# A hybrid decoder layer: the memory K/V phase moved from the prologue into branch B, and the HGRN tile prologue built one tile ahead

## The chip, the cores and the metric

The kernel runs on the 8 cores of one Trainium2 chip. Each core takes one of the eight prompt sequences (2048 tokens) and 16 of the 128 sample sequences (16 x 8 = 128 tokens), so 2176 rows of width 1024, and all cores run the same program without exchanging anything. The time is that of the slowest core, in microseconds of the device.

## The reference, cut to what matters

One decoder layer: RMS norm, a mixer with three branches that are merged by sigmoid gates, a residual, and a SwiGLU FFN.

```python
mk, mv = _memory_kv(mem, mem_norm_g, w_mem_kv)        # rmsnorm(mem) @ w_mem_kv, 256 x 1024, split in K and V
h = _rmsnorm(x, norm_pre_mix)
z = h @ w_in                                           # ca, cb, hq, hf, hi, hgate, mq, gates
# branch A: u = ca*sigmoid(cb); causal depthwise conv, width 31; LayerNorm; silu; @ w_conv_out
# branch B (HGRN2), in chunks of 32:
b = cumsum(logf); q_dec = q*exp(b); k_inv = k*exp(-b); k_end = k*exp(b_last - b)
scores = where(causal, q_dec @ k_inv.T, 0); o_intra = scores @ v
chunk_kv = k_end.T @ v
for each chunk: o = q_dec @ S;  S = decay * S + chunk_kv
o = rmsnorm(o + o_intra) * silu(hgate);  p_hg = o @ w_hg_out
# branch C: softmax(q @ mk.T / sqrt(128)) @ mv, 4 heads over 256 memory tokens; @ w_mem_out
merged = g0*p_conv + g1*p_hg + g2*p_mem;  out = merged @ w_out
x = x + rmsnorm(out);  x = x + rmsnorm(ffn(rmsnorm(x)))
```

K and V of the prompt's memory are outputs as well, and branch C of the prompt groups reads them.

## The kernel before, in words

**Order of the work.** The program is written as one list of operations. Each engine executes its own operations in the order of that list, and semaphore waits are derived from what each operation reads and writes (tiles, slots and PSUM banks have keys). Nothing reorders: an operation that waits holds up everything behind it on its engine. DMAs are issued by SyncE (activations, states, outputs) and by GpSimd (weights), in list order too, each waiting until its target is free.

**Stages.** After constants comes phase K (lines 488 to 513): the gain row, two memory tiles of 128 rows loaded into PXT buffers 1 and 2, normed and transposed into `memT`; then, for each of the two tiles, the K and the V product (8 matmuls of 512 columns each), a ScalarE copy, a store, and for V a VectorE cast into `Vbp`; then four transposed K products (8 matmuls of 256 columns each) into `KTp`. `memT` lies in arena slot 4 and the K and V weights in slots 0 to 3. Then come four VectorE operations that build the diagonal matrices of the depthwise convolution in slots 4 to 11 (`build_diag`), the loads of the branch A weights into slots 0 to 3, and the norm of the first eight input tiles.

After that the sequence is handled in two halves. A half goes through branch A, B, C and phase D (output projection, residual and, in the first half, the norm of the second half's inputs), in groups of 512 tokens (W = 512; two a half), and in the second half also the sample group with W = 128. The FFN follows at the end.

**Branch B, one group.** TensorE makes for each of 4 heads the f and the q product (8 matmuls each), then the v product for each of 4 tiles (8 each): 96 matmuls. ScalarE applies sigmoid and silu, each time with a table load, and casts v. VectorE then works per head: lower bound, a product scan, decays, q times the scan, a reciprocal (3.3 us), and the two k tensors. The recurrence follows, per tile of 128 tokens: four transposes of `kendT` into bank (1,1), four score products, a masked copy `smt` (the `causp` rows), four broadcasts `kems` (the `crowp` rows), then four chunks with four outer products and four state products on TensorE and three VectorE operations each (decay of `S`, `Sbf`, `S`). Then the norm over each head: squares, products with ones, the product for the output gate, square root and four reciprocals on VectorE; and `gate_pre` with 2, which computes the first two merge gates (16 matmuls) and their sigmoids ahead. `gate_merge` runs over eight column blocks: 4 projection matmuls, 8 gate matmuls (none for the gates made ahead), a sigmoid, and two VectorE operations.

**Scratch.** There are 17 tiles of 2 KB a partition (PGT) and four of 4 KB (PXT, each counted as two). Branch B takes 14 as whole tiles (`pgB`) and the remaining 11 as 22 halves (`hpB`), each list used in first-in first-out order.

## Time and profile before

| | us |
|---|---|
| median of 2 runs | 2527.04 (2526.27 to 2527.81) |
| the profiled execution | 2524.99 |
| its span on the slowest core (core 4) | 2523.4 |
| spans of the 8 cores | 2506.0 to 2523.4 |
| TensorE, VectorE, ScalarE busy | 1502.5, 958.5, 672.8 |

Times in the trace are microseconds from the start of the span. Busy time of an engine is what its instructions took; a wait is idle time in front of an instruction, shown with what ended it ("<-"). Matmuls are pipelined, so a single one shows a longer duration than the pace of a run of them; a run's duration divided by its count is the pace. The granted clock of TensorE is given as a share of 2.4 GHz: 1.00 is 2.4 GHz and 0.50 is 1.2 GHz.

### The profile page before, as it was taken

Reading aid. Unit: us, or ns where it says so; the run is one execution under the profiler, and the core shown is the slowest. Engines: PE = TensorE matmul, PEld = TensorE weight load, DVE = VectorE, ACT = ScalarE, POOL = GpSimd, SP = SyncE. Lnnn points to the kernel's source line nnn. Section 1 sums busy time; section 2 is a strip of 40 time slices with the busy share of each in tenths; the row PEclk is TensorE's granted clock in tenths of the full one; section 3 lists DMA queues with packets and bytes.
Section 4 is the critical chain, followed back from the end, with each engine's and each line's share of the span. In section 5 each row is a group of like instructions: output and inputs, shape, how many; then the busy total and the mean of one; then the engine's idle time right before and its main releaser. Section 6 shows DMA issues by size and latency. Waiting matters only on the chain.

```text
span 2523.4 us, 26078 instructions; the slowest of 8 cores (2506.0 to 2523.4 us)
## 1 busy us (share of the span) xinstructions
PE 1502.5 (60%) x9300; PEld 886.7 (35%) x9384; DVE 958.5 (38%) x1544; ACT 672.8 (27%) x1313; POOL 65.3 (3%) x81
## 2 busy tenths in 40 slices
PE   2379736454553267765465424544427888888886
PEld 1133322222221123343232223223216566666665
DVE  3311485962352212117777642321322222222222
ACT  2321402213322212223131203323213332322332
POOL 1000000000000000000000000000101000000000
PEclk9599857676776688987686756765768899999998
DMA  9304200310152400044000380036896100000000
GB/s 183 69 1 70 47 1 1 51 17 0 17 101 83 117 17 1 8 73 70 1 1 21 42 171 13 1 50 117 142 211 115 42 34 34 9 26 34 34 26 26
DMA packets 102823, 130.99 MB, mean 52 GB/s; under 512 B 12455, under 2 KB 83111, under 8 KB 102697
## 3 DMA queue, kind: packets, MB, share of 16 engines
q0 software_dynamic: 68560, 67.64, 18.6%
q1 hardware_dynamic: 34137, 61.69, 7.5%
q8 instruction: 77, 1.26, 0.2%
q14 instruction: 49, 0.40, 0.1%
HBM read 172.58 MB, written 24.38 MB: 78 GB/s over the span
## 4 chain that ended last, share of the span: by engine, by line
PE 43%; DVE 23%; ACT 11%; DMA 10%; issue 9%; another core or an unknown queue 3%; DVEq 1%; SPq 1%; POOL 0%; ACTq 0%; POOLq 0%
PE Q L335 41%; ACT pgt L299 4%; DVE pgt L319 3%; DVE pxt L308 3%; DVE S L308 3%; DMA arena<-w_down 3%; DVE pgt L316 3%; DVE pgt L308 2%; PE Q L346 2%; ACT L299 2%; DVE Sbf L308 2%; DVE arena L308 2%; ACT pxt L299 2%; DMA pxt<-x_all 2%
## 5 line engine op out<-in xcount | busy, mean ns | idle before, releaser
L299 ACT ACTIVATE pgt<-Q 128x512 f32<-128x512 f32 (+2 forms) x476 | 217.4, 474 | 988.7 <-PE Q L335 984.5
L335 PE MATMUL Q<-arena 128*128 128x512 bf16 (+2 forms) x2113 | 421.1, 356 | 8.2 <-ACT pgt L299 2.6
L335 PE MATMUL Q<-pgt,arena 128*128 128x256 bf16 (+3 forms) x3311 | 371.1, 274 | 70.4 <-ACT pgt L299 47.4
L335 PEld LDWEIGHTS Q<-pgt,arena 128*128 128x128 bf16 x3312 | 314.5, 102 | 121.4 <-issue 78.6
L335 PE MATMUL Q<-arena,pgt 128*128 128x512 bf16 (+1 forms) x1025 | 252.5, 409 | 116.5 <-DVE stat L308 37.7
L335 PEld LDWEIGHTS Q<-arena 128*128 128x128 bf16 x2152 | 202.6, 101 | 217.6 <-issue 18.0
L346 PE MATMUL Q<-identb,pgt 128*128 128x128 bf16 (+1 forms) x458 | 50.7, 273 | 328.6 <-DVE pgt L316 132.0
L308 DVE TENSOR_TENSOR pgt<-pgt,Q 128x256 bf16<-128x256 f32 (+1 forms) x198 | 78.2, 405 | 386.4 <-ACT pgt L299 381.6
L335 PE MATMUL Q<-pxt,arena 128*128 128x512 bf16 (+2 forms) x516 | 129.9, 381 | 156.7 <-DVE pxt L308 72.6
L299 ACT ACT_TABLE_LOAD x125 | 160.4, 1283 | 163.2 <-PE Q L335 94.7
L335 PEld LDWEIGHTS Q<-arena,pgt 128*128 128x128 bf16 (+1 forms) x1048 | 107.9, 105 | 256.9 <-issue 155.6
L346 PEld LDWEIGHTS Q<-identb,pgt 128*128 128x128 bf16 (+1 forms) x458 | 38.5, 124 | 344.5 <-issue 344.0
L335 PEld LDWEIGHTS Q<-pxt,arena 128*128 128x128 bf16 x528 | 50.7, 112 | 224.3 <-issue 201.8
L319 DVE RECIPROCAL pgt<-pgt 128x512 f32<-128x512 f32 (+1 forms) x40 | 112.7, 2848 | 40.3 <-ACT pgt L299 40.3
L335 PE MATMUL Q<-ubuf,arena 128*128 128x512 bf16 (+1 forms) x611 | 118.4, 348 | 8.7 <-DVE ubuf L308 4.9
L308 DVE TENSOR_TENSOR pgt<-Q,pgt 128x512 f32<-128x512 f32 (+1 forms) x82 | 50.2, 612 | 109.5 <-ACT pgt L299 61.6
L308 DVE TENSOR_TENSOR stat<-stat 128x1 f32<-128x1 f32 x70 | 11.0, 157 | 196.2 <-ACT pgt L299 196.0
L335 PEld LDWEIGHTS Q<-ubuf,arena 128*128 128x128 bf16 x620 | 56.4, 97 | 72.7 <-issue 17.3
L299 ACT ACTIVATE pgt<-pxt 128x512 f32<-128x512 f32 x72 | 45.1, 627 | 119.5 <-DMA pxt<-x_all 88.4
L335 PE MATMUL Q<-pgt,ones 128*128 128x512 f32 (+1 forms) x112 | 58.6, 660 | 28.9 <-ACT pgt L299 17.6
L335 PE MATMUL Q<-pxt 128*128 128x128 bf16 x215 | 39.9, 281 | 54.8 <-DVE pxt L308 45.3
L319 DVE RECIPROCAL stat<-stat 128x1 f32<-128x1 f32 (+2 forms) x90 | 15.0, 166 | 124.8 <-ACT stat L299 63.9
(126 smaller groups left out, 1369.3 us busy)
## 6 DMA issues: line engine op xcount, KB each, us to landing
arena<-w_in POOLq DMA_DIRECT2D x26, 1024.0 KB, 16.7
pxt<-x_all SPq DMA_DIRECT2D x34, 512.0 KB, 5.0
x1s<-pxt SPq DMA_DIRECT2D x17, 512.0 KB, 4.7
pxt<-x1s SPq DMA_DIRECT2D x17, 512.0 KB, 4.0
y<-pxt SPq DMA_DIRECT2D x17, 512.0 KB, 2.9
arena<-w_down POOLq DMA_DIRECT2D x11, 512.0 KB, 5.1
arena<-w_gate POOLq DMA_DIRECT2D x5, 1024.0 KB, 31.0
arena<-w_up POOLq DMA_DIRECT2D x5, 1024.0 KB, 39.5
```

The source lines that it names most:

```text
L299: return P.op("act", lambda e: e.activation(out=out, in_=in_, func=func, **kw), reads=reads, writes=writes)
L308: return P.op(eng, lambda e: e.tensor_tensor(out, a, b, op=op), reads=reads, writes=writes)
L316: return P.op("dve", lambda e: e.scalar_tensor_tensor(out, a, s, b, op0=op0, op1=op1), reads=reads, writes=writes)
L319: return P.op("dve", lambda e: e.reciprocal(out, in_), reads=reads, writes=writes)
L335: ins = e.matmul(out_ap, lhsT=l, rhs=r, start=(start and i == 0), stop=(stop and i == n - 1))
L346: ins = e.transpose(o_, i_, ident)
```

## The change

Four things are edited.

1. Phase K is split. `phaseK_front` (gain row, memory loads, norm, transposes) is written at the end of branch A of the first half, and `phaseK_back` (all products, copies, stores, casts) inside branch B's first group, after the v products and ahead of the VectorE work of the heads.
2. `memT` moves to PXT buffer 3, and the K and V weights to slots 14 to 17, which hold two of branch A's gate weights until its last merge. Their loads are written after those of branch B.
3. The recurrence is split into `tile_pre` (transposes, for prompt groups the broadcasts, scores, masked copy) and `tile_chain` (the rest), and `tile_pre` of the next tile is written ahead of `tile_chain` of this one. The broadcasts now stand before the masked copy.
4. Two sets of broadcasts and masks are alive at once, so `pgB` has 12 tiles and `hpB` 26 halves. `gate_pre` in branch B makes 0 gates ahead, where it made 2.

```diff
-            "K_k": (0, w_mem_kv[:, 0:512], 8), "K_v": (2, w_mem_kv[:, 512:1024], 8),
+            "K_k": (14, w_mem_kv[:, 0:512], 8), "K_v": (16, w_mem_kv[:, 512:1024], 8),
...
-        load_gain(gA[:], "gA", 4)
-        wK, wK_keys = wload("K_k")
-        wV, wV_keys = wload("K_v")
         for nm in ("A_co", "A_g0a", "A_g0b"):
             wload(nm)
-        memT = wview(4, 8, 256)
...
+        memT = PXT[:, 3, :].bitcast(BF16).rearrange("p (k t) -> p k t", k=8)
+        memT_keys = pxkeys(3)
+
+        def phaseK_front():
+            load_gain(gB, gB_keys, 4)
+            pgK = FreeList(pg_tiles[0:4])
+            for mt in range(2):
+                norm_tile_to_T(mem[128 * mt:128 * (mt + 1), :], 1 + mt, memT, 128 * mt, memT_keys, gB, gB_keys, pgK, (3, 1))
+
+        def phaseK_back(pool):
+            wK, wK_keys = wget("K_k")
+            wV, wV_keys = wget("K_v")
+            kb4 = [(2, 0), (2, 1), (3, 0), (3, 1)]
+            for mt in range(2):
+                for which, wv, wkeys, odram in ((0, wK, wK_keys, o_mk), (1, wV, wV_keys, o_mv)):
+                    bq = kb4[2 * mt + which]
+                    MM(bank(*bq), [(memT[:, k, 128 * mt:128 * (mt + 1)], wv[:, k, :]) for k in range(8)],
+                       memT_keys + wkeys, bk(*bq))
+                    t = pool.alloc()
+                    ACOPY(t.f, bank(*bq), bk(*bq), t.keys)
+                    DMA("sp", odram[128 * mt:128 * (mt + 1), :], t.f, t.keys, [], ("o", 2 * mt + which))
+                    if which == 1:
+                        VCOPY(Vbp[:, mt, :], t.f, t.keys, [("Vbp", mt)])
+                    pool.free(t)
+            for h in range(4):
+                bq = kb4[h]
+                MM(bank(*bq)[:, 0:256], [(wK[:, k, 128 * h:128 * (h + 1)], memT[:, k, :]) for k in range(8)],
+                   memT_keys + wK_keys, bk(*bq))
+                ACOPY(KTp[:, h, :], bank(*bq)[:, 0:256], bk(*bq), [("KTp", h)])
...
             for nm in ("B_i", "B_hgt", "B_ho", "B_g1a", "B_g1b"):
                 wload(nm)
             if hi == 0:
+                wload("K_k")
+                wload("K_v")
+                phaseK_front()
...
-            pgB = FreeList(all_t[0:14])
-            hpB = FreeList(halves_of(all_t[14:]))
+            pgB = FreeList(all_t[0:12])
+            hpB = FreeList(halves_of(all_t[12:]))
...
                     vbs.append(vb)
+                if hi == 0 and c0 == 0:
+                    phaseK_back(pgB)
                 for h in range(4):
...
+                st_next = tile_pre(0)
+                for tt in range(len(tiles)):
+                    st_cur = st_next
+                    if tt + 1 < len(tiles):
+                        st_next = tile_pre(tt + 1)
+                    tile_chain(tt, st_cur)
...
-                preB = gate_pre(pgB, w_g1a, k_g1a, w_g1b, k_g1b, c0, W, 2, [(0, 0), (0, 1)])
+                preB = gate_pre(pgB, w_g1a, k_g1a, w_g1b, k_g1b, c0, W, 0, [(0, 0), (0, 1)])
```

**VectorE, from branch A's last merge operation to head 0 of branch B.** Before, the first row is the last merge operation and head 0 starts in the next (`omlv,lbv`):

```order
L308 TENSOR_TENSOR arena<-Q,pgt 128x512
L313 TENSOR_SCALAR pgt<-pgt,omlv,lbv 128x512
L783 SCALAR_TENSOR_TENSOR pgt<-startp,pgt 128x512
L305 COPY decs<-pgt 128x16
```

Now (the `stat` rows are the norm of the two memory tiles, `Vbp` the cast of the memory values):

```order
L308 TENSOR_TENSOR arena<-Q,pgt 128x512
L308 TENSOR_TENSOR stat<-stat 128x1
L313 TENSOR_SCALAR stat<-stat 128x1
L319 RECIPROCAL stat<-stat 128x1
L316 SCALAR_TENSOR_TENSOR pgt<-pxt,stat,pgt 128x1024
L308 TENSOR_TENSOR stat<-stat 128x1
L313 TENSOR_SCALAR stat<-stat 128x1
L319 RECIPROCAL stat<-stat 128x1
L316 SCALAR_TENSOR_TENSOR pgt<-pxt,stat,pgt 128x1024
L305 CAST Vbp<-pgt 128x512 x2
L313 TENSOR_SCALAR pgt<-pgt,omlv,lbv 128x512
L795 SCALAR_TENSOR_TENSOR pgt<-startp,pgt 128x512
```

Ten operations more stand between the merge and head 0 (two norms of four, two casts), and the last two of them need the V products.

**TensorE, from branch A's last merge blocks to the recurrence's first transposes.** Before (`arena` x104 is the last gate product and the 96 products of the front):

```order
L335 MATMUL Q<-pxt,arena 128x512 x4
L335 MATMUL Q<-arena 128x512 x104
L346 MATMUL Q<-identb,pxt 128x128 x4
L335 MATMUL Q<-pgt 128x128
L335 MATMUL Q<-pxt 128x128 x3
L335 MATMUL Q<-pxt,pgt 128x128 x4
```

Now (`identb,pgt` x16 are the transposes of the memory tiles, `arena,pxt` x32 the K and V products, `pxt,arena` 128x256 x32 the transposed K):

```order
L335 MATMUL Q<-pxt,arena 128x512 x4
L335 MATMUL Q<-arena 128x512 x8
L346 MATMUL Q<-identb,pgt 128x128 x16
L335 MATMUL Q<-arena 128x512 x96
L335 MATMUL Q<-arena,pxt 128x512 x32
L335 MATMUL Q<-pxt,arena 128x256 x32
L346 MATMUL Q<-identb,pgt 128x128 x2
L346 MATMUL Q<-identb,pxt 128x128 x2
L335 MATMUL Q<-pgt 128x128 x2
L335 MATMUL Q<-pxt 128x128 x2
```

The 16 transposes now stand ahead of the 96 front products, and 64 products of phase K behind them.

**VectorE, the recurrence's first two tiles.** Before (`causp` is the masked copy, `crowp` the four broadcasts; the rest are state updates):

```order
L308 TENSOR_TENSOR pxt<-pgt,decs 128x512
L308 TENSOR_TENSOR pxt<-Q,causp 128x512
L308 TENSOR_TENSOR pxt<-Q,crowp 128x512 x4
L308 TENSOR_TENSOR S<-S,decs 128x512
L308 TENSOR_TENSOR Sbf<-S,Q 128x512
```

Now:

```order
L308 TENSOR_TENSOR pxt<-pgt,decs 128x512
L308 TENSOR_TENSOR pxt<-Q,crowp 128x512 x4
L308 TENSOR_TENSOR pxt<-Q,causp 128x512
L308 TENSOR_TENSOR pxt<-Q,crowp 128x512 x4
L308 TENSOR_TENSOR pxt<-Q,causp 128x512
L308 TENSOR_TENSOR S<-S,decs 128x512
L308 TENSOR_TENSOR Sbf<-S,Q 128x512
L308 TENSOR_TENSOR S<-S,Q 128x512
```

The second tile's broadcasts and mask stand ahead of the first tile's state updates; each later tile's pair moves up by one tile in the same way, and the number of operations is the same.

## Rows read from the trace of the kernel before

**Rows 1.** The page: its span, and the chain that ended last by engine.

```profile
span 2523.4 us, 26078 instructions; the slowest of 8 cores (2506.0 to 2523.4 us)
...
PE 43%; DVE 23%; ACT 11%; DMA 10%; issue 9%; another core or an unknown queue 3%; DVEq 1%; SPq 1%; POOL 0%; ACTq 0%; POOLq 0%
```

**Rows 2.** Instructions by time, prologue: start, duration, engine, line, operation, wait before.

```profile
18.20 0.61 PE L346 MATMUL Q<-identf,pxt 36*128 36x36 f32 x4 [18.20 <-DMA pxt<-vec]
...
21.15 0.17 DVE L313 TENSOR_SCALAR omlv<-lbv 128x4 f32<-128x4 f32 x1 [0.40 <-ACT lbv L299]
...
50.80 16.90 DVE L308 TENSOR_TENSOR arena<-identf,vecT 128x3968 bf16<-128x3968 f32 x4 [2.39 <-PE Q L335]
...
67.61 0.15 DVE L308 TENSOR_TENSOR stat<-stat 128x1 f32<-128x1 f32 x1
...
114.84 14.97 PE L335 MATMUL Q<-arena 128*128 128x512 bf16 x62 [0.22 <-issue]
```

**Rows 3.** Instructions by time: branch A's end and branch B's front, first group.

```profile
291.53 0.69 DVE L308 TENSOR_TENSOR arena<-Q,pxt 128x512 f32<-128x512 f32 x1 [0.62 <-ACT pxt L299]
...
294.51 22.61 PE L335 MATMUL Q<-arena 128*128 128x512 bf16 x102
...
295.21 0.87 POOL L289 DMA_DIRECT2D arena<-w_in  x1 [37.09 <-PE Q L335]
...
298.92 0.55 DVE L313 TENSOR_SCALAR pgt<-pgt,omlv,lbv 128x512 f32<-128x512 f32 x1 [1.04 <-ACT pgt L299]
...
330.51 0.69 DVE L308 TENSOR_TENSOR pxt<-pgt,decs 128x512 bf16<-128x512 f32 x1
```

**Rows 4.** Busy time by stretch: PE, PEld, DVE, ACT, POOL, clock, DMA, GB/s.

```profile
294.30:331.30 37.00, 22.71 (x104) 10.18 (x104) 31.17 (x34) 19.06 (x25) 0.87 (x1) 0.88 0.19 28
...
331.30:382.40 51.10, 18.91 (x177) 13.14 (x177) 44.74 (x68) 2.06 (x4) 0.00 (x0) 0.50 0.00 1
```

**Rows 5.** Instructions by time: products after the recurrence, and the gate merge.

```profile
388.37 10.31 PE L335 MATMUL Q<-arena 128*128 128x512 bf16 x47
...
416.83 1.01 PE L335 MATMUL Q<-pxt,arena 128*128 128x512 bf16 x2 [18.15 <-DVE pxt L308]
...
421.50 1.89 PE L335 MATMUL Q<-arena 128*128 128x512 bf16 x8
```

**Rows 6.** DMA issues: count, size, landing; whole span, last row 292 to 330.

```profile
pxt<-x_all SPq DMA_DIRECT2D x34, 512.0 KB, 5.0
...
pxt<-mem SPq DMA_DIRECT2D x2, 512.0 KB, 15.8
...
arena<-w_in POOLq DMA_DIRECT2D x1, 1024.0 KB, 10.3
```

**Rows 7.** Instructions by time: norm of the two memory tiles in phase K.

```profile
24.29 0.63 ACT L299 ACTIVATE pgt<-pxt 128x512 f32<-128x512 f32 x1 [3.25 <-DMA pxt<-mem]
...
26.43 1.28 ACT L299 ACT_TABLE_LOAD   x1 [0.60 <-DVE stat L313]
...
27.72 0.20 ACT L299 ACTIVATE stat<-stat 128x1 f32<-128x1 f32 x1
...
35.89 1.01 PE L346 MATMUL Q<-identb,pgt 128*128 128x128 bf16 x8 [5.15 <-DVE pgt L316]
```

**Rows 8.** Instructions by time: last V copy and its cast in phase K.

```profile
47.29 0.58 ACT L302 COPY pgt<-Q 128x512 f32<-128x512 f32 x1 [1.14 <-PE Q L335]
...
47.98 0.43 DVE L305 CAST Vbp<-pgt 128x512 bf16<-128x512 f32 x1 [3.02 <-ACT pgt L302]
```

**Rows 9.** Instructions by time: products after the sample group's recurrence.

```profile
1506.75 4.36 PE L335 MATMUL Q<-arena 128*128 128x128 bf16 x48
```

**Rows 10.** Instructions by time: VectorE at the boundary of the first two tiles.

```profile
345.13 0.68 DVE L308 TENSOR_TENSOR pxt<-Q,causp 128x512 bf16<-128x512 f32 x1
...
345.74 2.47 DVE L308 TENSOR_TENSOR pxt<-Q,crowp 128x512 bf16<-128x512 bf16 x4
...
348.13 0.68 DVE L308 TENSOR_TENSOR S<-S,decs 128x512 f32<-128x512 f32 x1
```

More of the change, by code:

```diff
@@ L494, in build_program @@
-        memT_keys = akeys(4, 2048)
-        pgK = FreeList(pg_tiles)
-        for mt in range(2):
-            norm_tile_to_T(mem[128 * mt:128 * (mt + 1), :], 1 + mt, memT, 128 * mt, memT_keys, gA[:], ["gA"], pgK, (3, 1))
-        for mt in range(2):
-            for which, wv, wkeys, odram in ((0, wK, wK_keys, o_mk), (1, wV, wV_keys, o_mv)):
-                bq = which
-                MM(bank(0, bq), [(memT[:, k, 128 * mt:128 * (mt + 1)], wv[:, k, :]) for k in range(8)],
-                   memT_keys + wkeys, bk(0, bq))
-                t = pg_tiles[2 * mt + which]
-                ACOPY(t.f, bank(0, bq), bk(0, bq), t.keys)
-                DMA("sp", odram[128 * mt:128 * (mt + 1), :], t.f, t.keys, [], ("o", 2 * mt + which))
-                if which == 1:
-                    VCOPY(Vbp[:, mt, :], t.f, t.keys, [("Vbp", mt)])
@@ new lines, in phaseK_back @@
+        def phaseK_back(pool):
[18 more added lines that the diff above has]
+                ACOPY(KTp[:, h, :], bank(*bq)[:, 0:256], bk(*bq), [("KTp", h)])
+            dump("KTp", KTp[:], [128, 4, 256], [("KTp", h) for h in range(4)], BF16)
@@ L808, in build_program, with tile_pre @@
                     dump("ke0", kendT[0].b, [128, 512], kendT[0].keys, BF16)
-                for tt, ti in enumerate(tiles):
+                nch = 128 // CH
+                def tile_pre(tt):
                     tc = 128 * tt
-                    gc = c0 + tc
                     tcs = slice(tc, tc + 128)
-                    vb = vbs[tt]
-                    nq = 1 if kind == "p" else 4
                     ptb = bank(1, 1).bitcast(BF16)
@@ L834, in build_program, with build_kems, tile_chain @@
                        caus[:].unsqueeze(1).to_broadcast([128, 4, 128]), ALU.mult, bk(*sb_) + ["causp", "causs"], smt.keys)
+                    st_["smt"] = smt
+                    return st_
+                def build_kems(st_, q_):
+                    for h in range(4):
+                        km = hpB.alloc()
+                        crow = crowp[:, 0:4] if kind == "p" else crows[:, 4 * q_:4 * q_ + 4]
+                        TT(km.b.rearrange("p (c d) -> p c d", c=4), st_["kps"][h][0].unsqueeze(1).to_broadcast([128, 4, 128]),
+                           crow.unsqueeze(2).to_broadcast([128, 4, 128]), ALU.mult, st_["kps"][h][1] + ["crowp", "crows"], km.keys)
+                        st_["kems"][h] = km
+                def tile_chain(tt, st_):
+                    tc = 128 * tt
+                    tcs = slice(tc, tc + 128)
+                    vb = vbs[tt]
+                    smt = st_["smt"]
+                    kems = st_["kems"]
                     for h in range(4):
@@ L852, in build_program @@
                                 load_states(bq + 1)
-                        kvs = []
                         kb_ = psq_bank()
```

35 lines of the change are left out of this document (10 added, 25 removed).

## The prediction

> **What bounds the kernel now.** I read the page first, then the busy times by stage, then instructions in order of time at the places that the change touches. The page says that no single engine bounds the program: TensorE is busy 60% of the span, VectorE 38%, and the chain that ended last runs 43% through TensorE and 23% through VectorE [rows 1]. It is a relay, so each edit has to be priced in its own stage. Three stages matter.
>
> In the prologue TensorE waits for the eight normalised input tiles, and those wait for VectorE: the four diagonal matrices occupy it from 50.80 to 67.70, the first tile statistic comes at 67.61, and branch A's first product starts at 114.84 [rows 2]. The diagonals stand that late because they share arena slots with the memory tensor of phase K.
>
> In branch B's front VectorE is the limit. For the first group it starts head 0 at 298.92, two matmul blocks after the branch begins, and finishes head 3 at 331.2 (330.51 plus 0.69), while TensorE has done its 104 products (the row has 102 of their records) by 317.1 [rows 3]. TensorE then has spare time and VectorE has none: it is busy 31.17 of those 37.0 us [rows 4]. In the recurrence that follows VectorE is busy 44.74 of 51.1 us in 68 instructions, TensorE 18.91 [rows 4].
>
> In the gate merge TensorE is the limit: eight gate products take 1.89 us [rows 5] and go at 0.217 us each in a long run (104 in 22.61 [rows 3]), so the 12 of one column block take 2.6 us, against two VectorE operations of 0.69.
>
> **The profiled execution** took 2524.99 us around a span of 2523.4; the runs' median is 2527.04, 2.05 above. The sum below is made against 2524.99.
>
> **Edit 1, phase K leaves the prologue.** The VectorE queue now reaches the diagonals right after the small operation at 21.15, so they run from about 21.4 to 38.3 (16.90 us, the same four instructions) [rows 2]. Everything from the first statistic (67.61) to the first product of branch A (114.84) is then 29.3 us earlier, if the inputs are there. Input tile 0 shares its buffer with the little vectors that TensorE transposes at 18.20 to 18.81, so its load is issued at about 18.9. Under full weight traffic the memory tiles took 15.8 us to land [rows 6]; that gives 34.7, and its two squares, which took phase K less than 2.1 us (from 24.29 to the load at 26.43 [rows 7]), are done by 36.8, before 38.3. The A weights are now queued at the start, as fourth and fifth of five loads, and needed only at 87; hidden. The first square root needs the table load of 1.28 us that phase K used to pay [rows 7]. Term: **-28.0 us**. Bounds: -29.3 if the load is hidden too, -22 if tile 0 lands as late as 15.8 plus half of that again.
>
> **Edit 2a, the memory norm in front of branch B.** TensorE's queue now has the 16 memory transposes between the last gate product of branch A and the first product of B, and every later product waits behind them. The first memory tile's buffer is read by VectorE until 292.2 (291.53 plus 0.69) [rows 3]. A 512 KB load lands in 5.0 us when the engines are free [rows 6], so at 297.2. From the first square to the end of the second transpose batch phase K took 35.89 + 1.01 - 24.29 = 12.6 us, one table load included [rows 7]. So TensorE is released at about 309.9. Before, it went on at about 296.2 (8 of the 104 products belong to the merge, 0.217 us each, from 294.51). Loss so far 13.7 us. The gain row for this norm and SyncE's queue are covered: nothing else stands in it in that stretch.
>
> The idle TensorE comes back at the lower of its clocks. After a wait of 18.15 us the 12 products from 416.83 to 421.3 took 4.5 us where 2.6 would do [rows 5]; I take 2 us.
>
> **Edit 2b, K and V products ahead of VectorE's heads.** In VectorE's queue the two casts into Vbp now stand ahead of head 0. They need the memory values, and those come after all 96 front products: 309.9 + 2 + 96 x 0.217 = 332.7, then 32 K/V products x 0.217 = 6.9, at 339.6; the copy of 0.58 and the cast of 0.43 [rows 8] end at about 340.9. Head 0 starts there and not at 298.92: 42.0 us late. Term: **+42.0 us**. From there the heads run as before (32.3 us), and the 32 short KT products lie beside them. ScalarE's eight activations with a table load each keep pace with TensorE. The K weights are issued at about 296 to 297, behind one of branch B [rows 3]; one alone lands in 10.3 us [rows 6], three in a row within 31, at 328, before TensorE asks for them at 332.7. Bounds: +27 if all of the memory norm hid, +56 if the weights came 15 us late.
>
> ScalarE switches tables twice more at this place. The row shows 1.28 us for the load alone [rows 7]. The Trainium skill, page "ScalarE: Activation LUTs", section "What ACT_TABLE_LOAD costs", adds a drain of about 1.38 us to each switch; by it this term would be 2.8 us larger. In this trace the activation starts at 27.72, at the end of the load of 26.43, with no such gap; so the trace disagrees, and the row decides.
>
> **Edit 3, no gates computed ahead in branch B.** The pool shrinks from 14 to 12 tiles, and the two early gates (16 products) move from VectorE's reciprocals, where they ran inside the 47 products of 10.31 us from 388.37 while TensorE had nothing else, into the merge, which TensorE bounds [rows 5]. The cover is gone: 16 x 0.217 = 3.5 us a group, and 0.2 us because the sigmoid's table load now lies in the merge: 3.7 x 4 prompt groups = **+14.8 us**. In the sample group 48 products took 4.36 us [rows 9], so 16 cost 1.5, and the table load some 0.8: **+2.3 us**. Bounds for both together: +8 (half absorbed by waits on VectorE) to +22.
>
> **Edit 4, the tile prologue one tile ahead.** At a tile boundary VectorE goes from the mask product (345.13, 0.68 us) to the four broadcasts (345.74, 2.47 us) and on to the state update at 348.13, with no idle time [rows 10]. These 3.2 us a tile are VectorE's own work; moving them one tile earlier in the same queue changes the order and not the sum. TensorE gets its operands earlier and waits for the state instead. Only the first tile of a group has a wait, and there the broadcasts may start 0.4 us sooner. Term: **0**. Bounds: -25 us (all 6.4 us a group in which VectorE wasn't busy in the recurrence, 51.1 less 44.74, times 4) to +4 (the second tile's transposes wait for the first tile's broadcasts, 1 us a group).
>
> **Sum:** -28.0 + 42.0 + 14.8 + 2.3 + 0 = +31.1, so 2524.99 + 31.1 = **2556 us**; 1.1% above the median.
>
> **Rivals.** *The pipelining pays.* If part of the recurrence's idle time is a handoff between TensorE and VectorE at tile boundaries, up to 25 us come back, and the kernel ends near 2531, no slower than before within what can be measured. For it: VectorE is idle 6.4 us a group. Against: 68 instructions a group with 0.1 us between dependent ones make all of it, and the boundary rows show none [rows 10]. It decides if broadcasts stand more than 1 us behind the preceding update. Chance 0.10, 2531 to 2544.
>
> *The memory tiles come late.* The second memory tile is loaded from about 295.3, and the three weight loads begin then; if it needs 15.8 us as in the prologue [rows 6] and not 5.0, it lands at 311 where ScalarE wants it at 304.7. That is 6 us, and up to 12 if the first tile suffers as well: 2562 to 2568, clearly slower than before. It decides when the landing passes 10 us. For it: all loads were slow while weights moved. Against: the weight's packets began only 3.4 us after its issue. Chance 0.20. The Trainium skill, page "DMA: Bandwidth & Descriptors", section "Issuing engines are not separate DMA queues", has the loads of all queues interleave on the same 16 engines, which would make this the case.
>
> *The gates or the norm hide.* If the merge isn't bound by TensorE throughout, or the memory norm overlaps branch A's end, 8 to 15 us less: 2541 to 2548. Chance 0.14.
>
> *The K weights are late*, some 15 us or more: 2570 and up. To pass 2577.6 they would have to land 22 us after TensorE asks for them, 58 us after their issue, against 10.3 for one alone. Chance 0.06.
>
> *The prologue gives more, or something I did not see frees TensorE:* below 2531, chance 0.04.
>
> **Numbers.** The forecast itself, 2548 to 2562, has 0.46. The likeliest value is 2556. From 2538 to 2568 all but 0.2 is held: out fall the lower part of the first rival, the last two rivals and some of the rest. 2% of 2527.04 is 50.5 us, about what a measurement of this kernel can tell from no change. Faster by that needs 80 us less than the sum: 0.01. Slower needs 2577.6: 0.04. Within: 0.95.
>
> **What the changed profile would show.** Branch A's first 128x512 product near 87 (edit 1). After branch A 16 transposes into the memory tensor, and TensorE's first branch B product 13 to 14 us after its last merge product (2a). VectorE's scan of head 0 some 44 us after the last merge operation of branch A, just behind the Vbp casts (2b). Merges of 96 products and about 21 us instead of 17.5 (3). The recurrence of a group still 50 us, VectorE busy about 45 (4). I am wrong if the first scan comes less than 35 us after the merge, if merges keep their length, or if the recurrence shortens by over 1 us a group.

## Result, and the profile after

The changed kernel took 2561.02 us in the median of 11 runs, the kernel before, on the same chips, 2529.79 in the median of 10. A disturbance of whole dies lengthens some executions of either kernel by several per cent; medians contain them, ratios do not, so I go by ratios. The ratio is **1.0112 [1.0091, 1.0133]**: 28 us slower (23 to 34), which is less than 2%. The profiled execution of the changed kernel took 2553.13 us, 28.1 above the 2524.99 of the one before. The forecast was 2556.

The page of the changed kernel, its span, busy times and chain of waits by engine:

```profile
span 2551.6 us, 26106 instructions; the slowest of 8 cores (2535.7 to 2551.6 us)
...
PE 1498.9 (59%) x9384; PEld 885.0 (35%) x9384; DVE 959.0 (38%) x1544; ACT 676.4 (27%) x1315; POOL 65.6 (3%) x81
...
PE 44%; DVE 23%; ACT 11%; DMA 10%; issue 8%; another core or an unknown queue 3%; DVEq 1%; POOL 1%; SPq 0%; ACTq 0%; POOLq 0%
```

No engine has much more to do (ScalarE 3.6 us, VectorE 0.5, TensorE less), and the shares are those of [rows 1] within a point. The page cannot explain 28 us; the places can. The slowest core is now core 1 (before, core 4). All starts below are from core 1. First the prologue, instructions by time, to be read against [rows 2]:

```profile
21.14 0.61 PE L346 MATMUL Q<-identf,pxt 36*128 36x36 f32 x4 [21.14 <-DMA pxt<-vec]
...
24.16 16.89 DVE L308 TENSOR_TENSOR arena<-identf,vecT 128x3968 bf16<-128x3968 f32 x4
...
40.97 0.15 DVE L308 TENSOR_TENSOR stat<-stat 128x1 f32<-128x1 f32 x1
...
89.00 6.20 PE L335 MATMUL Q<-arena 128*128 128x512 bf16 x19
```

The diagonals have moved from 50.80 to 24.16, the first statistic from 67.61 to 40.97 and branch A's first product from 114.84 to 89.00. Then the place to which phase K went, from branch A's last merge operation on, against [rows 3]:

```profile
272.56 0.69 DVE L308 TENSOR_TENSOR arena<-Q,pgt 128x512 f32<-128x512 f32 x1 [1.90 <-ACT pgt L299]
...
273.40 0.63 ACT L299 ACTIVATE pgt<-pxt 128x512 f32<-128x512 f32 x1 [0.94 <-DVE arena L308]
...
285.02 1.01 PE L346 MATMUL Q<-identb,pgt 128*128 128x128 bf16 x8 [5.17 <-DVE pgt L316]
285.83 23.39 PE L335 MATMUL Q<-arena 128*128 128x512 bf16 x96
...
309.05 7.07 PE L335 MATMUL Q<-arena,pxt 128*128 128x512 bf16 x32
...
313.45 0.43 DVE L305 CAST Vbp<-pgt 128x512 bf16<-128x512 f32 x1 [28.57 <-ACT pgt L302]
...
316.90 0.43 DVE L305 CAST Vbp<-pgt 128x512 bf16<-128x512 f32 x1 [3.03 <-ACT pgt L302]
317.24 0.54 DVE L313 TENSOR_SCALAR pgt<-pgt,omlv,lbv 128x512 f32<-128x512 f32 x1
...
317.89 1.23 DVE L795 TENSOR_TENSOR_SCAN pgt<-startp,pgt 128x512 f32<-128x512 f32 x1
```

The figure to read is in the first cast: VectorE stood idle for 28.57 us in front of a cast of 0.43 us. Head 0's inputs were there long before, but its operations stand behind that cast. Third, the recurrence and the merge, by stretches (PE, PEld, DVE, ACT, POOL busy, granted clock, DMA share, GB/s) and by time, against [rows 4, 5]:

```profile
348.50:399.50 51.00, 16.73 (x177) 13.45 (x177) 44.95 (x69) 2.06 (x4) 0.00 (x0) 0.50 0.00 0
...
433.00:457.00 24.00, 23.00 (x97) 9.96 (x98) 10.13 (x15) 5.46 (x8) 0.00 (x0) 0.90 0.00 1
```

```profile
433.68 1.87 PE L335 MATMUL Q<-pxt,arena 128*128 128x512 bf16 x4 [21.61 <-DVE pxt L308]
435.34 3.04 PE L335 MATMUL Q<-arena 128*128 128x512 bf16 x8
```

VectorE is still busy 45 of 51 us in the recurrence. The merge keeps TensorE busy in 23 of 24 us, and now has eight gate products right behind the first four projections, where the first two column blocks had none.

To keep a mechanism apart from the ending of a run, I measured the same intervals in every kernel. Each number is a median over the 8 cores of the profiled execution, in us, read from the timelines: the first product scan of the first group; from there to VectorE's first multiplication by the norm's gain (column "heads and recurrence", which therefore also holds the norm's squares, its products with ones, the output gate's product and the four reciprocals); from there to the first scan of the next group (column "norm and merge": the scaling by norm and gate, then the merge); the same two for the second half's first group; and the span.

| kernel | first scan | heads and recurrence | norm and merge | second half: heads and recurrence | norm and merge | span |
|---|---|---|---|---|---|---|
| before | 299.1 | 111.3 | 28.6 | 110.3 | 28.3 | 2515.6 |
| after | 317.6 | 109.8 | 32.5 | 110.5 | 32.5 | 2549.0 |
| x1_gates0 | 300.0 | 111.4 | 32.6 | 110.4 | 32.6 | 2537.2 |
| x2_gates0_pipe | 299.8 | 111.3 | 32.6 | 111.5 | 32.7 | 2538.6 |
| x3_kdefer | 317.0 | 109.9 | 28.4 | 110.3 | 28.3 | 2530.1 |
| x4_vbp_act | 291.5 | 110.8 | 32.8 | 112.1 | 33.1 | 2530.6 |
| x5_kdefer_act | 291.5 | 110.6 | 28.9 | 112.3 | 29.0 | 2512.0 |
| x7_diag_first | 302.5 | 111.2 | 28.8 | 112.0 | 29.4 | 2526.4 |
| x8_knorm_in_a | 276.8 | 110.5 | 28.5 | 112.0 | 29.0 | 2493.7 |
| x9_best | 256.4 | 110.5 | 28.4 | 112.0 | 29.0 | 2477.8 |
| x10_vec_first | 305.8 | 109.8 | 32.4 | 110.9 | 32.7 | 2532.8 |
| x11_best2 | 257.7 | 110.8 | 28.5 | 112.1 | 29.0 | 2483.5 |

Behind branch B of the second half all twelve kernels execute the same work, and it took 974 to 986 us in the profiled executions (median over the cores, from that half's first score product in branch C to the end). The first half's two intervals agree within 0.5 us between kernels whose operations there are the same; the second half's first one does not, and ranges from 110.3 to 112.3. So the first half's intervals decide a mechanism here, and the ratio only its rough total.

### The profile page after: what moved, and what is told of

Same layout as the page of the kernel before. It is cut to its first block, busy times and chain, and to the rows that moved or that the text cites. A ratio compares the mean times of both kernels' runs of the same rounds, so it can differ in the third digit from the quotient of the medians.

```text
span 2551.6 us, 26106 instructions; the slowest of 8 cores (2535.7 to 2551.6 us)
## 1 busy us (share of the span) xinstructions
PE 1498.9 (59%) x9384; PEld 885.0 (35%) x9384; DVE 959.0 (38%) x1544; ACT 676.4 (27%) x1315; POOL 65.6 (3%) x81
## 4 chain that ended last, share of the span: by engine, by line
PE 44%; DVE 23%; ACT 11%; DMA 10%; issue 8%; another core or an unknown queue 3%; DVEq 1%; POOL 1%; SPq 0%; ACTq 0%; POOLq 0%
PE Q L335 42%; ACT pgt L299 5%; DVE pgt L319 3%; DVE pgt L308 3%; DMA arena<-w_down 3%; DVE pgt L316 3%; DVE S L308 3%; DVE pxt L308 2%; PE Q L346 2%; ACT L299 2%; DVE Sbf L308 2%; DVE arena L308 2%; ACT pxt L299 2%; DMA pxt<-x_all 2%
## 5 line engine op out<-in xcount | busy, mean ns | idle before, releaser
L335 PE MATMUL Q<-pgt,arena 128*128 128x256 bf16 (+3 forms) x3368 | 385.3, 275 | 115.2 <-DVE pgt L308 63.5
L335 PE MATMUL Q<-arena 128*128 128x512 bf16 (+1 forms) x2088 | 424.3, 362 | 3.8 <-ACT pgt L299 2.7
L335 PE MATMUL Q<-pxt,arena 128*128 128x512 bf16 (+3 forms) x504 | 113.8, 355 | 123.8 <-DVE pxt L308 51.4
L335 PE MATMUL Q<-pxt,Sbf 128*128 128x32 bf16 x160 | 29.5, 224 | 57.4 <-DVE Sbf L308 57.4
```

The costliest lines, as they stand in the source:

```text
L335: ins = e.matmul(out_ap, lhsT=l, rhs=r, start=(start and i == 0), stop=(stop and i == n - 1))
```

## Experiments

Ratios are to the kernel before, each with its 95% interval; 0.1% is 2.5 us.

### Edit 3 alone: x1_gates0

```diff
# the kernel before, with
-                preB = gate_pre(pgB, w_g1a, k_g1a, w_g1b, k_g1b, c0, W, 2, [(0, 0), (0, 1)])
+                preB = gate_pre(pgB, w_g1a, k_g1a, w_g1b, k_g1b, c0, W, 0, [(0, 0), (0, 1)])
```

> The kernel before with one edit: branch B computes 0 merge gates ahead instead of 2. My theory: the 16 products a group lose their cover and lengthen each of the four prompt merges by 3.7 us and the sample merge by about 2, so +17 us against before (ratio 1.0067), and the time from one group's first output norm operation to the next group's first scan grows from 28.6 to 32.4 us. Rival (the merge is bound by ScalarE and VectorE in part, and absorbs the products): +8 us or less, and that time grows by under 2 us.

Measured: 1.0048 [1.0029, 1.0068], that is 12 us (7 to 17). The interval of norm and merge grows from 28.6 to 32.6 and from 28.3 to 32.6, about 4 us a group, with the heads and the recurrence untouched. The total's interval reaches down to the rival's 8 us, but the rival wanted the merge to grow by under 2 us, and it grew by 4. Gates made ahead were free and are not any more; 16 products a group that stood beside VectorE's work now stand in the path.

### Edits 3 and 4, phase K left where it was: x2_gates0_pipe

```diff
# the changed kernel, with the phase K of before: K loads, norm and products ahead of build_diag
-                if hi == 0 and c0 == 0:
-                    phaseK_back(pgB)
```

> Phase K as before, in the prologue; of the change only the tile prologue one tile ahead, the pools of 12 tiles and 26 halves, and no gates ahead. My theory: the pipelining moves VectorE's own work inside VectorE's queue and is worth 0 to 1 us a group, so the time is that of the run with the gates alone within 3 us (+14 to +18 against before). Rival 1, the pipelining pays: 8 or more us below that run. Rival 2, the small pool of whole tiles costs: 5 or more us above it. The time from a group's first scan to its first output norm operation says it directly: 108.3 us before in the second group; theory 107.5 to 108.5, rival 1 under 106, rival 2 over 109.5.

Measured: 1.0076 [1.0051, 1.0100], that is 19 us (13 to 25), 7 us above x1 where my theory allowed 3. Heads and recurrence take 111.3 us, as without the pipelining, and the interval that I had named, the second group's, is 108.2 us (108.1 in x1, 108.3 before): inside the theory's range, above rival 1's limit of 106 and below rival 2's of 109.5. The start of the recurrence in x1 (core 0), by time:

```profile
334.13 0.69 DVE L308 TENSOR_TENSOR pxt<-Q,causp 128x512 bf16<-128x512 f32 x1 [1.27 <-PE Q L335]
334.74 2.47 DVE L308 TENSOR_TENSOR pxt<-Q,crowp 128x512 bf16<-128x512 bf16 x4
337.13 0.68 DVE L308 TENSOR_TENSOR S<-S,decs 128x512 f32<-128x512 f32 x1
```

and in x2 (core 4), where the second tile's mask and broadcasts stand ahead of the first tile's updates:

```profile
333.74 2.48 DVE L308 TENSOR_TENSOR pxt<-Q,crowp 128x512 bf16<-128x512 bf16 x4 [0.84 <-PE Q L335]
336.14 0.68 DVE L308 TENSOR_TENSOR pxt<-Q,causp 128x512 bf16<-128x512 f32 x1
337.07 2.49 DVE L308 TENSOR_TENSOR pxt<-Q,crowp 128x512 bf16<-128x512 bf16 x4 [0.24 <-PE Q L335]
...
340.07 0.68 DVE L308 TENSOR_TENSOR S<-S,decs 128x512 f32<-128x512 f32 x1
```

From the first operation to the first state update it is 3.0 us in x1 and 6.3 in x2: the second tile's 3.2 us now stand ahead of that update, and are missing from the next boundary. The order changed and the sum did not. That the pipelining pays is excluded. A cost of a few us is neither shown nor excluded: the intervals of the two ratios overlap; of the 7 us between them, the second half's recurrence carries 1.1 (111.5 against 110.4), but the changed kernel and x3, which differ by the same edits 3 and 4, have 110.5 and 110.3 there.

### Edits 1 and 2 alone: x3_kdefer

```diff
# the changed kernel, with the recurrence, the pools (14 tiles, 22 halves) and gate_pre(..., 2) of before
-                st_next = tile_pre(0)
-                for tt in range(len(tiles)):
...
+                for tt, ti in enumerate(tiles):
```

> Only phase K is moved as in the change (memory norm at the end of branch A, products and casts in branch B's first group); recurrence, pools and gates as before. My theory: the prologue gives back 24.6 us, head 0 of the first group starts 42 to 43 us later after branch A, less about 1, so +17 us against before (ratio 1.0065), and the first scan stands about 18 us later in the program than before (at 317 to 318 us). Rival (the deferral costs so much only because the pool is short of tiles and the stores of K and V hold buffers): first scan at most 5 us later than before, +5 us or less in all.

Measured: 1.0032 [1.0009, 1.0054], 8 us (2 to 14); the cores' median span is 14.5 us longer. The first scan comes at 317.0, as in the changed kernel, and the merges are short again. On core 5:

```profile
313.28 0.43 DVE L305 CAST Vbp<-pgt 128x512 bf16<-128x512 f32 x1 [28.40 <-ACT pgt L302]
...
317.72 1.22 DVE L795 TENSOR_TENSOR_SCAN pgt<-startp,pgt 128x512 f32<-128x512 f32 x1
```

The wait at the cast belongs to the move of phase K, not to the pools or the pipelining. My theory held for the scan and missed the total: the late scan and the shorter heads make 16.4 us (17.9 less 1.4), above the 14 at which the ratio's interval ends. The profiled execution's median span has 14.5 of them. Where the rest went is open.

### The cast taken off VectorE: x4_vbp_act

```diff
# the changed kernel, with
-                    if which == 1:
-                        VCOPY(Vbp[:, mt, :], t.f, t.keys, [("Vbp", mt)])
+                    if which == 1:
+                        ACOPY(Vbp[:, mt, :], bank(*bq), bk(*bq), [("Vbp", mt)])
...
-                if hi == 0 and c0 == 0:
-                    phaseK_back(pgB)
                 for h in range(4):
+                    if hi == 0 and c0 == 0 and h == 2:
+                        phaseK_back(FreeList(px_as_pg[4:6]))
+                    if hi == 0 and c0 == 0 and h == 3:
+                        phaseK_kt()
```

ScalarE casts from PSUM itself, the copies use PXT buffer 2, and the products and copies of K and V are written before heads 2 and 3.

> The changed kernel with one repair: the two casts into Vbp are done by ScalarE straight from PSUM, the copies that are stored use two free buffers, and these ScalarE operations are written among the heads, so VectorE no longer waits for the K and V products ahead of head 0. TensorE's order is the same. My theory: what is left of the deferral's cost is the memory norm ahead of the front (14 us and the slow products behind it), the first scan comes 18 to 22 us after branch A's last merge operation instead of 45.3, and the whole is 24 to 28 us below the changed kernel, about +3 to +7 against before. Rival (TensorE's 64 more products are what delays the recurrence, and VectorE's wait only mirrors it): the recurrence starts within 5 us of the changed kernel's, and the time is at most 5 us below it.

Measured: 1.0040 [1.0025, 1.0055], 0.7% (18 us) below the changed kernel, where I expected 24 to 28. The first scan is 26.1 us earlier, at 291.5, and 19.6 us behind the merge, as expected; the heads take 1.0 us more than in the changed kernel, and behind branch B the profiled execution was 5 us longer. Core 4:

```profile
271.64 0.69 DVE L308 TENSOR_TENSOR arena<-Q,pgt 128x512 f32<-128x512 f32 x1 [1.90 <-ACT pgt L299]
...
284.11 1.01 PE L346 MATMUL Q<-identb,pgt 128*128 128x128 bf16 x8 [5.17 <-DVE pgt L316]
...
291.26 1.23 DVE L801 TENSOR_TENSOR_SCAN pgt<-startp,pgt 128x512 f32<-128x512 f32 x1
...
312.16 0.59 ACT L302 CAST Vbp<-Q 128x512 bf16<-128x512 f32 x1
```

TensorE is released as late as before, but the scan comes 6 us after the end of the last transposes and not 32. The cast itself happens at 312, beside VectorE's work, and nobody waits for it. This is the decisive experiment for edit 2b: the same products at nearly the same time, and the wait is gone. The copies' buffers changed with it; that they were not what VectorE waited for is said by x3, where the larger pool left the wait at 28.40 us.

### Edits 1 and 2 with that repair, without 3 and 4: x5_kdefer_act

```diff
# x3_kdefer with the edit of x4_vbp_act
```

> The deferral of phase K alone, with the repair of the fourth run (Vbp cast by ScalarE, K and V copies written among the heads), and with the recurrence, pools and two early gates of the kernel before. My theory: terms add, so 26 us off the deferral's +16.5: -8 to -10 us against before (ratio 0.9965), first scan at 291 to 292 us against 299.1. Rival (with the larger merge and pools of before something else holds the first group): no faster than before, first scan after 295.

Measured: 0.9985 [0.9972, 0.9999], 4 us below the kernel before (0.3 to 7). The first scan came where expected, at 291.5, and the rival fell, but the total is half of the 8 to 10 us that I expected (the scan is 7.6 us earlier than before). The move of phase K is then worth little: 25 us won in the prologue, and 17 of them paid back at the seam, where the scan now comes 19.6 us behind the last merge operation instead of 2.4, through TensorE's wait for the memory norm (14 us) and the cold products behind it.

### The diagonals first, phase K kept in the prologue: x7_diag_first

```diff
# the kernel before, with
-            "K_k": (0, w_mem_kv[:, 0:512], 8), "K_v": (2, w_mem_kv[:, 512:1024], 8),
+            "K_k": (14, w_mem_kv[:, 0:512], 8), "K_v": (16, w_mem_kv[:, 512:1024], 8),
...
-        memT = wview(4, 8, 256)
+        memT = wview(32, 8, 256)
...
+        build_diag()   # ahead of phase K's norm and products
```

> The kernel before with phase K left in the prologue, but with its storage apart (K and V weights in slots 14 to 17, the memory tensor in slot 32) and the diagonals built first. It tells whether the prologue's gain needs the deferral or only the free slots. My theory: the ScalarE/VectorE chain of norms is what the prologue waits for once the diagonals are early, so phase K adds two tiles of 6.2 us and its copies to it: branch A starts at 100 to 106 us instead of 114.8, -9 to -14 us in all, about half of what the deferral gains there (24.4). Rival (phase K hides entirely under the loads and the diagonals): branch A starts at 92 or earlier.

Measured: 1.0017 [0.9998, 1.0035]. My theory fell. The diagonals start at 21.33, but branch A's first product comes at 118.97, later than the 114.84 of before. Core 2:

```profile
21.33 16.89 DVE L308 TENSOR_TENSOR arena<-identf,vecT 128x3968 bf16<-128x3968 f32 x4
24.17 0.63 ACT L299 ACTIVATE pgt<-pxt 128x512 f32<-128x512 f32 x1 [3.03 <-DMA pxt<-mem]
...
38.14 0.15 DVE L308 TENSOR_TENSOR stat<-stat 128x1 f32<-128x1 f32 x1
...
50.35 13.19 PE L335 MATMUL Q<-arena 128*128 128x512 bf16 x64 [1.25 <-ACT arena L302]
...
61.65 3.17 SPq L289 DMA_DIRECT2D pxt<-x_all  x4
...
70.44 0.63 ACT L299 ACTIVATE pgt<-pxt 128x512 f32<-128x512 f32 x1 [6.44 <-DMA pxt<-x_all]
...
72.08 0.16 DVE L308 TENSOR_TENSOR stat<-stat 128x1 f32<-128x1 f32 x1 [10.83 <-ACT pgt L299]
...
118.97 6.30 PE L335 MATMUL Q<-arena 128*128 128x512 bf16 x17
```

The first memory tile is squared at 24.17, as before (24.29), but its statistic has to wait on VectorE until 38.14, behind the diagonals. Phase K's products so run from 50.35 and not from 38.15, and with them everything behind phase K moves back: SyncE's queue is held by the K and V stores, the input tiles are first asked for at 61.65 (48.80 before), and the first of them is squared at 70.44 (57.05). That is 13.4 us lost.

The diagonals had not been covered before, though. In the kernel before (core 4) the first input tile was squared long before its statistic could be taken:

```profile
57.05 0.63 ACT L299 ACTIVATE pgt<-pxt 128x512 f32<-128x512 f32 x1 [5.89 <-DMA pxt<-x_all]
...
58.40 0.19 ACT L299 ACTIVATION_READ_ACCUMULATOR pgt<-pxt 128x1 f32 x1
```

From the end of the squares, 58.59, to the first statistic at 67.61 VectorE was still at the diagonals: 9 us in which the input norm stood. In x7 the statistic follows the first square by 1.64 us (70.44 to 72.08), where it was 10.6 before. So the free slots won these 9 us, and the later phase K lost 13.4: branch A starts 4.1 us later. What edit 1 won (25 us), it won because phase K left; the diagonals stand in front of the first statistic in the changed kernel as well (squares done at 32.53, statistic at 40.97). A placement that x7 leaves untried is the diagonals behind the memory norm's last VectorE operation (35.74 in the kernel before) and ahead of the first cast into Vbp, where VectorE is idle for 8.78 us, half of what the diagonals take; it would need the free slots and no deferral. The kernel also loads the first two weights of branch A ahead of its gate weights; that was not run apart.

### The memory norm inside branch A: x8_knorm_in_a

```diff
# x5_kdefer_act, with
-                phaseK_front()
...
+            if hi == 0:
+                phaseK_load()          # at the start of branch A
...
+                kj = phaseK_fronts(pgA) if hi == 0 and c0 == 0 else None
                 for j in range(4):
+                    if j == 2 and kj is not None:
+                        phaseK_norm_back(kj, pgA)
```

> The run before last (deferral with the repair), and the memory norm taken from the branch boundary into branch A's convolution, where ScalarE and VectorE idle; TensorE keeps the 16 transposes there. My theory: the stall of about 15 us in front of branch B goes, 2 to 3 us of transposes stay: 12 to 13 us below that run, -20 to -22 us against before (ratio 0.992), first scan at 279 us. Rival (the front then meets K and V weights that haven't landed, or the products no longer fit behind the front): at most 5 us below that run.

Measured: 0.9916 [0.9895, 0.9936], 21 us below the kernel before (16 to 27) and 17 below x5, where I expected 12 to 13; the first scan comes at 276.8, 14.7 us earlier than in x5. Core 0:

```profile
125.75 0.61 PE L346 MATMUL Q<-identb,pgt 128*128 128x128 bf16 x8
...
127.61 0.61 PE L346 MATMUL Q<-identb,pgt 128*128 128x128 bf16 x8 [1.25 <-ACT pxt L302]
...
274.40 0.69 DVE L308 TENSOR_TENSOR arena<-Q,pgt 128x512 f32<-128x512 f32 x1 [1.90 <-ACT pgt L299]
276.78 1.23 DVE L811 TENSOR_TENSOR_SCAN pgt<-startp,pgt 128x512 f32<-128x512 f32 x1
```

The scan follows the last merge operation by 2.4 us as it did in the kernel before, where it was 19.6 in x5: 17.2 us go at the seam. Branch A itself takes 2.5 us more (185.5 us from its first product to its last merge operation, 183.0 in x5), which is the stretch from the first transpose to the end of the last (125.75 to 128.22, with a wait of 1.25 us in it). The kernel also gives branch A fewer scratch tiles; that was not run apart. Net: 14.7 us.

### And the input norm one tile ahead: x9_best

```diff
# x8_knorm_in_a, with
-        build_diag()
...
+                    return norm_front(x_all[128 * ti:128 * (ti + 1), :], (n_ + 1) % 4, gA[:], ["gA"], pg0)   # buffer was n_ % 4
...
+                jt_ = p0_front(0)
                 for n_, ti in enumerate(tl_):
+                    if n_ < 4:
+                        build_diag((n_,))
+                    jn_ = p0_front(n_ + 1) if n_ + 1 < len(tl_) else None
+                    norm_back(jt_, hT, lc, [("hT", lc // 128)], pg0, (3, n_ % 2))
+                    jt_ = jn_
```

> The previous run's kernel, and the prologue's norm written one tile ahead (the squares and statistic of tile n+1 before the transposes of tile n) with the four diagonal builds between the first tiles instead of ahead of all. My theory: the chain of 6.2 us a tile is latency, with ScalarE busy 3 us of it and VectorE 1.8, so writing it one tile ahead, unlike the recurrence, hides waits: the norms take about 4 us a tile and run beside the diagonals, branch A starts between 60 and 68 us instead of 89, -45 us against before in all (ratio 0.982). Rival (the input tiles and weights arrive too slowly at 8 cores): branch A starts after 78.

Measured: **0.9828 [0.9807, 0.9849]**, 43 us below the kernel before (38 to 49), the best of all and what I expected; branch A starts at 67.5 to 69.5 on the eight cores, at the late end of the 60 to 68 that I gave. Core 2:

```profile
59.59 0.99 ACT L302 COPY arena<-Q 128x1024 bf16<-128x1024 bf16 x1
...
62.74 1.00 ACT L302 COPY arena<-Q 128x1024 bf16<-128x1024 bf16 x1
...
68.59 15.07 PE L335 MATMUL Q<-arena 128*128 128x512 bf16 x64
```

A tile now takes 3.15 us, where the kernel before took 6.16 (eight tiles in the 47 us from the first statistic to the first product, [rows 2], give 5.9); the first four tiles, each with a diagonal of 4.29 us between its operations, take 6.48. Three edits act together here and were not run apart: the norm one tile ahead, the diagonals between the tiles, and the buffers, counted one further, so that input tile 0 no longer shares its buffer with the little vectors. Its load went out at 8.54 and its square came at 26.68 (21.83 and 30.99 in the changed kernel, core 1). The pace of the last four tiles belongs to the first of the three. This is the same edit as the change's fourth, a prologue one step ahead, in a place where it pays: one tile's norm goes square, statistic, root, reciprocal, scaling, transpose, copy over three engines that mostly wait for each other, so two tiles overlap.

### The little vectors first: x10_vec_first and x11_best2

```diff
+        DMA("sp", PXT[0:36, 0, 0:512], vec36, [], pxkeys(0), ("x", 0))
-        for dst, src, key in ((identb, c_identb, "identb"), (identf, c_identf, "identf"),
+        for dst, src, key in ((identf, c_identf, "identf"), (identb, c_identb, "identb"),
...
-        DMA("sp", PXT[0:36, 0, 0:512], vec36, [], pxkeys(0), ("x", 0))
```

x10 is the changed kernel with this edit, x11 is x9 with it.

> The changed kernel with one edit: SyncE issues the load of the small vectors (and of the float identity) first instead of after nine constants. In the changed kernel the diagonals began at 23 to 25 us on the eight cores, and not at 21.4 as I had taken from before, because that load took 12.9 us from issue to TensorE's use while five weight loads ran. My theory: it now lands ahead of the weights' packets, the diagonals start at 7 to 9 us, and what then ends last is input tile 0, at 24 to 30; branch A and everything behind move up by 10 to 15 us against the changed kernel (first scan 303 to 308 us). Rival (the vectors wait for the weights wherever they stand, since they share the engines): diagonals no earlier than 20, no more than 3 us gained.

> The fastest kernel so far (the deferral repaired, the memory norm in branch A's convolution, the input norm one tile ahead) with the same edit. Here the diagonals stand between the input tiles, so an early vector load helps only through input tile 0, whose buffer the vectors hold until TensorE has read them, and through the first sigmoid on ScalarE. My theory: the first statistic comes 3 to 8 us earlier than 28.3, in all -48 to -52 us against before (ratio 0.980 to 0.981). Rival (the input tiles, not the vectors, are late from tile 1 on): first scan within 2 us of the run without the edit (256.4).

Measured: x10 1.0059 [1.0034, 1.0084], first scan at 305.8, 11.8 us earlier than in the changed kernel, as expected; x11 0.9839 [0.9815, 0.9862], first scan at 257.7 against 256.4 in x9, no gain: here my theory fell. x10, core 1:

```profile
3.83 0.61 PE L346 MATMUL Q<-identf,pxt 36*128 36x36 f32 x4 [3.83 <-DMA identf<-c_identf]
...
6.85 16.89 DVE L308 TENSOR_TENSOR arena<-identf,vecT 128x3968 bf16<-128x3968 f32 x4
8.85 43.74 SPq L289 DMA_DIRECT2D pxt<-x_all  x8
...
28.40 0.63 ACT L299 ACTIVATE pgt<-pxt 128x512 f32<-128x512 f32 x1 [21.73 <-DMA pxt<-x_all]
```

x11, core 6:

```profile
8.50 45.13 SPq L289 DMA_DIRECT2D pxt<-x_all  x8
...
28.49 0.63 ACT L299 ACTIVATE pgt<-pxt 128x512 f32<-128x512 f32 x1 [21.80 <-DMA pxt<-x_all]
```

The transposes of the vectors, at 21.14 in the changed kernel, come at 3.83, and the diagonals at 6.85. Then the landing of input tile 0 ends last: it is there at 28.4, 19.5 us after its issue, with five weight loads under way. x11 had nothing to win, because its premise was wrong: in x9 input tile 0 has a buffer of its own, so its load did not wait for the vectors. It was issued at 8.54 in x9 and at 9.07 in x11, and squared at 26.68 and 27.19 (core 2 of both). The first statistic came at 28.3 in x9 and at 28.8 in x11, not the 3 to 8 us earlier that I expected; and the diagonals lie between the tiles in both, so that taking the vectors forward frees nobody.

## Why the prediction was right

The forecast was the likeliest case and the time fell in it. By its own steps:

**Edit 1, -28.0 expected, about -25 measured.** Branch A's first product went from 114.84 to 89.00, 25.8 us, and its last merge operation from 297.19 to 272.56, 24.6 us. The step was mis-sized by 3 us, most of it in one place: the vectors' transposes came at 21.14 where they had come at 18.20 [rows 2], and the diagonals at 24.16 instead of 21.4. I had taken the start of the chain as fixed. Five weight loads of 1 MB stand ahead of the vectors in either kernel; the two of phase K have become two of branch A, and the vectors were used 10.3 us after their issue before (7.93) and 12.9 us after it now (8.24). With phase K in front they came at 16.8 to 20.8 on the cores of four kernels, without it at 19.1 to 22.5 on those of five; why is open. x10 shows that this load is on the path. Another 1.2 us lie in branch A itself, from its first product to its last merge operation, and nothing here explains them. The other limit that I named, input tile 0, stayed hidden: its square is at 30.99, before the diagonals end.

**Edit 2a, 13.7 and 2 for the cold start; 14 and 2.6 measured.** The memory norm ran from the first square at 273.40 to the end of the second transposes at 286.03: 12.63 us, against 12.6 out of [rows 7]. Its first tile had landed by then, and the second by 275.8, before ScalarE came to it at 280.85; they took 3.8 and 5.1 us. The 96 products took 23.39 us, 2.6 more than 96 x 0.217; the granted clock was 0.50 from 279 to 290, while TensorE waited and began them, and 1.00 from 291 to 309 (core 1). x8 takes all of this away from the seam: 17.2 us there, 14.7 net of what it adds in branch A.

**Edit 2b: the scan comes 45.3 us after the last merge operation (272.56 to 317.89), where it came 2.4 us after it; 42.9 us later, 42.0 expected.** The wait is the 28.57 us in front of the cast. x3 shows it without edits 3 and 4, and x4 removes it by changing who casts, where that is written, and the copies' buffers. 26 of the 43 us are this queue order; the norm and the cold start are the rest, 17.2 us between x5 and x8. One small gain was missing in my sum: when head 0 starts late, its inputs are ready, and the heads take 1.4 us less; 0.85 of them are a wait of VectorE for ScalarE at 301.92 in the kernel before, which is gone.

**Edit 3, +14.8 and +2.3 expected.** The four norm-and-merge intervals grew by 3.8, 3.7, 4.2 and 3.3 us, 15.0 together; the sample group's merge grew by about 2.7. As a total x1 gives 12 us (7 to 17) where 17 was expected, the upper end.

**Edit 4, 0 expected.** -0.2 us in the second group's heads and recurrence (108.1 against 108.3), +0.2 in the third's (110.5 against 110.3); VectorE busy 44.95 us as against 44.74 [rows 4]. The operations at the boundary were in one full queue, and no order of them is shorter. That *pipelining pays* is excluded for this place.

**The rivals.** *The memory tiles come late* needed a landing of over 10 us. It was 3.8 and 5.1 us, though only the first load, at 268.00, went out ahead of the weights: the second, at 270.74, stood just behind a weight load of 1 MB (270.58); and the second tile's square (280.85) followed the copy of the first without a wait. That the loads of all queues share the same 16 engines, as the Trainium skill, page "DMA: Bandwidth & Descriptors", section "Issuing engines are not separate DMA queues", has it, agrees with the prologue (19.5 us for input tile 0 in x10 beside five weight loads). It did not decide here, where the second tile needed no more than 5.1 us beside the weights. *The K weights are late*: the K and V weights landed in 21.0 us (median of the two) after their issue from 271.44 on, and TensorE asked for them at 309.05, and went from one group of products to the next without a gap. *The gates or the norm hide*: excluded by x1 and x8.

The Trainium skill's drain of about 1.38 us with each table load (page "ScalarE: Activation LUTs", section "What ACT_TABLE_LOAD costs") is not seen in this case: in the front of the changed kernel loads and activations alternate with no gap between them (core 1):

```profile
295.85 1.28 ACT L299 ACT_TABLE_LOAD   x1
297.14 0.60 ACT L299 ACTIVATE pgt<-Q 128x512 f32<-128x512 f32 x1
297.76 1.28 ACT L299 ACT_TABLE_LOAD   x1
```

**The sum.** The median span over the cores grew by 33.4 us, the slowest core's by 28.2, the ratio says 28 (23 to 34), the forecast 31.1. The places themselves add up to -24.2 + 42.9 - 1.4 + 15.0 + 2.7 = 35 us (medians over the cores). So the mechanisms and their sizes were right within 4 us each, but that the total lies within 3 us of the forecast owes something to luck: the places say 4 more than forecast, the ratio 3 less. What of the difference between these is the ending's variation and what a further small effect, the runs do not tell. Open as well: the heads and recurrence of the second half took about 112 us in x4, x5, x7, x8, x9 and x11, 111.5 in x2, and 110.3 before, with no edit that all of these share alone.

## What to carry to other kernels

An operation costs what stands behind it in its engine's queue, not its own duration: before work is moved, list the queues on which it stands, find for each the time at which its operands come, and put whatever comes late behind the work that is ready, or on an engine that idles there. Building one step ahead pays where the step is a chain of waits over several engines (6.16 to 3.15 us a tile of the input norm) and not where one engine is full (the recurrence, 45 of 51 us); and what it needs in scratch may take away cover that was free, here 4 us a group for the gates made ahead. Moved work belongs beside a stage that leaves its engines idle: phase K's norm cost 17.2 us at the seam of two branches and 2.5 inside the convolution.

## What the runs showed of the hardware

- A small load behind large ones pays for them: the little vectors (72 KB) let TensorE start at 21.14 when they were issued behind the weight loads, and at 3.83 when they came first. Input tile 0 (512 KB) was used at 26.68, 28.49 and 28.40 when issued at 8.54, 8.50 and 8.85 (x9, x11, x10) and at 30.99 when issued at 21.83, so asking 13 us earlier won 2.5 to 4.3; over the whole kernel before, the median of the 34 loads of this size is 5.0 [rows 6].
- ScalarE's alternation of table load and activation runs at 1.91 us a pair (295.85 to 297.76), the 1.28 and 0.60 of its parts.
- TensorE's granted clock was 0.50 in the first group's recurrence in every kernel, where it is busy about a third of the time (15.41 of 44 us before, 13.86 in the changed kernel, core 2). The 96 products right behind the stall of the memory norm took 2.6 us more than at the pace before: they began at 0.50 and went on at 1.00.
